# The combined input weight read in two wide sweeps instead of one column block after the other

## The edit

w_in is read in sweeps over its rows. Slot a is one row block of the columns 0 to 4159 (cq, ckv, k_rope, za, ub, zb; runs of 16,640 bytes). Then come row blocks of the columns from gate_lr on, each in two halves: g (rank, zc, gate columns; runs of 14,400 bytes) and h (the rest of the gates; 14,336 bytes). So all projections of a sweep accumulate side by side in different banks. The steps of latent attention and of pooling stand between the row blocks of the second sweep, with the small weights (pool, uq, uk, uv) placed in the stream there. qk and vc keep their slots; qk now stands alone, right after the second sweep. The three gates are kept in SBUF until their branches.

```diff
-SLOTS = {"za": (8, 2, WIDTH), "zb": (8, 2, WIDTH), "zc": (8, 2, WIDTH), "ub": (8, 2, WIDTH), "vc": (8, 2, WIDTH), "qk": (8, 2, 2 * LORA),
-         "ckv": (4, 4, LORA), "cq": (4, 4, LORA), "small": (1, KT, SMALL), "uq": (4, 1, HEADS * QW), "uk": (2, HEADS // 2, LORA),
-         "uv": (2, 2, WIDTH), "pool": (1, 2 * GROUPS, 256), "out": (8, 2, D)}
+A_COLS = C_QC
+G_COLS = G_RANK + WIDTH + D + NCOL
+H_COLS = 2 * D - NCOL
+SLOTS = {"a": (KT, 1, A_COLS), "g": (KT, 1, G_COLS), "h": (KT, 1, H_COLS), "qk": (8, 2, 2 * LORA), "vc": (8, 2, WIDTH), "uq": (4, 1, HEADS * QW),
+         "uk": (1, HEADS, LORA), "uv": (2, 2, WIDTH), "pool": (1, 2 * GROUPS, 256), "out": (8, 2, D)}
...
-STREAM = (_all("za") + _mixed("ckv", "zb") + _all("small") + _all("cq") + _all("uq") + _all("uk") + _all("ub") + _all("uv")
-          + _all("pool") + _mixed("qk", "zc")
-          + [s for name in ("gate1", "branch1", "vc", "gate0", "branch0", "gate2", "branch2", "out") for s in _all(name)])
+STREAM = (_all("a") + _gates(0, 3) + _all("pool") + _all("uq") + _gates(3, 5) + _all("uk") + _gates(5, 10) + _all("uv")
+          + _gates(10, KT) + [s for name in ("qk", "branch1", "vc", "branch0", "branch2", "out") for s in _all(name)])
...
+            for kt in range(KT):
+                first, end = kt == 0, kt == KT - 1
+                w = slot("a", kt)[:, 0]
+                w_z = w[:, A_ZA:].rearrange("p (s n) -> p s n", s=3)
+                for tb in range(TB):
+                    tokens = hT[:, kt, tb * P:(tb + 1) * P]
+                    mm(bank[tb], tokens, w[:, LORA:2 * LORA], start=first, stop=end)
+                    mm(bank[KR_BANKS[tb]][:, 0:ROPE], tokens, w[:, A_KROPE:A_ZA], start=first, stop=end)
+                for j in range(G4):
+                    mm(bank[2][group(j), 0:P], h_own[:, kt, :], w[:, j * P:(j + 1) * P], start=first, stop=end)
+                for j in range(G4):
+                    mm(bank[4][group(j), :].rearrange("p (s n) -> p s n", s=2), h_own[:, kt, :], w_z[:, 0:3:2, j * 256:(j + 1) * 256],
+                       start=first, stop=end)
+                for j in range(G4):
+                    last = mm(bank[5][group(j), 0:256], poolT[:, kt, group(j)], w_z[:, 1, j * 256:(j + 1) * 256], start=first, stop=end)
+                last.then_inc(slot_used, 1)
+                if kt < R_END // NCOL:
+                    spread_rows(kt)
...
+            def gates_and_zc(first_kt, end_kt):
+
+                for kt in range(first_kt, end_kt):
+                    first, end = kt == 0, kt == KT - 1
+                    w = slot("g", kt)[:, 0]
+                    mm(bank[LR_BANK][0:G_RANK, 0:SEQ], w[:, 0:G_RANK], hT[:, kt, :], start=first, stop=end)
+                    for j in range(G4):
+                        mm(bank[ZC_BANK][group(j), 0:256], h_own[:, kt, :], w[:, G_ZC + j * 256:G_ZC + (j + 1) * 256], start=first, stop=end)
+                    for c in range(3 * G4):
+                        if c == G4 + 1:
+                            last.then_inc(slot_used, 1)
+                            w = slot("h", kt)[:, 0]
+                        at = G_GATES + c * NCOL - (G_COLS if c > G4 else 0)
+                        last = mm(bank[GATE_BANKS[c // G4]][group(c % G4), :], h_own[:, kt, :], w[:, at:at + NCOL], start=first, stop=end)
+                    last.then_inc(slot_used, 1)
```

More of the change, by code:

```diff
@@ L60 @@
 C_GATES = C_ZC + WIDTH
+N_IN = C_GATES + 3 * D
 RING = 22528
@@ L65, with _gates @@
 PAIRED = ("branch0", "branch1", "branch2", "out")
-SLOTS = {"za": (8, 2, WIDTH), "zb": (8, 2, WIDTH), "zc": (8, 2, WIDTH), "ub": (8, 2, WIDTH), "vc": (8, 2, WIDTH), "qk": (8, 2, 2 * LORA),
-         "ckv": (4, 4, LORA), "cq": (4, 4, LORA), "small": (1, KT, SMALL), "uq": (4, 1, HEADS * QW), "uk": (2, HEADS // 2, LORA),
-         "uv": (2, 2, WIDTH), "pool": (1, 2 * GROUPS, 256), "out": (8, 2, D)}
+A_COLS = C_QC
+G_COLS = G_RANK + WIDTH + D + NCOL
+H_COLS = 2 * D - NCOL
+A_KROPE, A_ZA, A_UB = C_KROPE, C_ZA, C_UB
+G_ZC, G_GATES = G_RANK, G_RANK + WIDTH
+SLOTS = {"a": (KT, 1, A_COLS), "g": (KT, 1, G_COLS), "h": (KT, 1, H_COLS), "qk": (8, 2, 2 * LORA), "vc": (8, 2, WIDTH), "uq": (4, 1, HEADS * QW),
+         "uk": (1, HEADS, LORA), "uv": (2, 2, WIDTH), "pool": (1, 2 * GROUPS, 256), "out": (8, 2, D)}
 for _n in range(3):
-    SLOTS[f"gate{_n}"], SLOTS[f"branch{_n}"] = (16, 1, D), (4, 2, D)
+    SLOTS[f"branch{_n}"] = (4, 2, D)
 def _all(name):
     return [(name, k) for k in range(SLOTS[name][0])]
-def _mixed(name, other):
-    per = SLOTS[other][0] // SLOTS[name][0]
-    return [s for k, slot in enumerate(_all(name)) for s in (slot, *_all(other)[k * per:(k + 1) * per])]
-STREAM = (_all("za") + _mixed("ckv", "zb") + _all("small") + _all("cq") + _all("uq") + _all("uk") + _all("ub") + _all("uv")
-          + _all("pool") + _mixed("qk", "zc")
-          + [s for name in ("gate1", "branch1", "vc", "gate0", "branch0", "gate2", "branch2", "out") for s in _all(name)])
+def _gates(first, end):
+    return [(name, k) for k in range(first, end) for name in ("g", "h")]
+STREAM = (_all("a") + _gates(0, 3) + _all("pool") + _all("uq") + _gates(3, 5) + _all("uk") + _gates(5, 10) + _all("uv")
+          + _gates(10, KT) + [s for name in ("qk", "branch1", "vc", "branch0", "branch2", "out") for s in _all(name)])
 AT = {slot: n for n, slot in enumerate(STREAM)}
@@ L197, in trunk_kernel @@
         glaT = h_all[:, 0:KT * P].rearrange("p (k t) -> p k t", k=KT)
-        gate, merged, mergedT = (h_all[:, KT * P + n * NCOL:KT * P + (n + 1) * NCOL] for n in range(3))
+        merged, mergedT = (h_all[:, KT * P + n * NCOL:KT * P + (n + 1) * NCOL] for n in range(2))
         head_mem = sb("head_mem", [P, 4 * WIDTH])
@@ L201, in trunk_kernel @@
         q_lat, q_latT, mix_latT, soft = (head_mem[:, n * WIDTH:(n + 1) * WIDTH] for n in range(4))
+        gates = [head_mem[:, n * NCOL:(n + 1) * NCOL] for n in range(3)]
         q_lat = q_lat.rearrange("p (m c) -> p m c", m=2)
@@ L383, in _ @@
             pe.wait_ge(rows_landed, 32)
             pe.wait_ge(poolT_done, 4)
-            pe.wait_ge(za_done, 1)
[L386 to L395, removed]
@@ L396, in _ @@
-            spread_rows(4)
-            pe.wait_ge(zb_silu, 1)
[L400 to L404, removed]
+            for kt in range(KT):
[16 more added lines that the diff above has]
+                    spread_rows(kt)
@@ new lines, in turn @@
+            def turn(dst, src, ready, at, done):
+                pe.wait_ge(ready, at)
+                for n in range(2):
+                    last = nc.tensor.transpose(dst[:, n * P:(n + 1) * P], src.rearrange("p (c t) -> p t c", t=2)[:, n], ident)
+                last.then_inc(done, 1)
+            def gates_and_zc(first_kt, end_kt):
[12 more added lines that the diff above has]
+                    last.then_inc(slot_used, 1)
@@ L426, in _ @@
-            for tb in range(TB):
-                last = mm(bank[4][0:G_RANK, SEQ + tb * P:SEQ + (tb + 1) * P], kr_lr[:, tb, ROPE:SMALL], ident, start=True, stop=True)
-            last.then_inc(small_turned, 1)
+                last = mm(bank[0][0:ROPE, tb * P:(tb + 1) * P], k_rope[:, tb].rearrange("p s f -> p (s f)"), ident, start=True, stop=True)
+            last.then_inc(kr_turned, 1)
             pe.wait_ge(cq_done, 1)
             nc.tensor.transpose(bank[1][:, 0:P], cq_tok, ident).then_inc(cq_turned, 1)
-            pe.wait_ge(smallT_done, 2)
@@ L434, in _ @@
[L434 to L438, removed]
+            for n in range(2):
+                last = nc.tensor.transpose(bank[2][:, n * P:(n + 1) * P], pooled[:, n * P:(n + 1) * P], ident)
+            last.then_inc(pooled_turned, 1)
+            gates_and_zc(2, 3)
@@ L440, in _ @@
+            pe.wait_ge(pooledT_done, 1)
+            w = slot("pool", 0)
+            for kt in range(2):
+                for g in range(GROUPS):
+                    last = mm(bank[2][group(g), 0:256], pooledT[:, kt, group(g)], w[:, 2 * g + kt, :], start=kt == 0, stop=kt == 1)
+            last.then_inc(slot_used, 1)
             pe.wait_ge(cqT_done, 1)
-            project("uq", bank[3], 2 * QW, lambda kt, j: cqT[:, kt, :])
+            pe.wait_ge(krT_done, 1)
+            project("uq", bank[0], 2 * QW, lambda kt, j: cqT[:, kt, :])
@@ L443, in _ @@
+            gates_and_zc(3, 4)
             pe.wait_ge(q_rope_done, 2)
             for m in range(2):
-                nc.tensor.transpose(bank[2][:, m * P:(m + 1) * P], q_tok[:, m, 0:NOPE], ident)
+                nc.tensor.transpose(bank[1][:, m * P:(m + 1) * P], q_tok[:, m, 0:NOPE], ident)
             for m in range(2):
-                last = mm(bank[2][0:ROPE, (2 + m) * P:(3 + m) * P], q_rope[:, m].rearrange("p s f -> p (s f)"), ident, start=True, stop=True)
+                last = mm(bank[1][0:ROPE, (2 + m) * P:(3 + m) * P], q_rope[:, m].rearrange("p s f -> p (s f)"), ident, start=True, stop=True)
@@ L448, in _ @@
             last.then_inc(q_turned, 1)
+            turn(bank[2], yb, yb_done, 1, yb_turned)
+            gates_and_zc(4, 5)
```

(124 more changed lines are left out.)

206 lines of the change are left out of this document (80 added, 126 removed).

## The computation

```python
def hybrid_layer(x, ...):                    # x: (1, 256, 2048) float32
    h = rmsnorm(x, norm_g)
    proj = h @ w_in                          # w_in: (2048, 13392) float32
    (c_q, c_kv, k_rope, z_a, u_b, z_b, q_c, k_c, v_c, gate_lr, z_c, gates) = split(
        proj, (512, 512, 64, 1024, 1024, 1024, 512, 512, 1024, 16, 1024, 3 * 2048))
    y_a = mla_branch(c_q, c_kv, k_rope, ..., mla_w_uq, mla_w_ukv, cos, sin) * silu(z_a)
    y_b = pool_branch(u_b, pool_w, pool_scale) * silu(z_b)
    y_c = gla_branch(q_c, k_c, v_c, gate_lr, gla_w_gate, gla_b_gate, gla_norm) * silu(z_c)
    p = einsum('bsnw,nwd->bsnd', stack([y_a, y_b, y_c], 2), w_branch)   # w_branch: (3, 1024, 2048)
    g = sigmoid(gates + b_merge)             # (1, 256, 3, 2048)
    return x + sum(g * p, 2) @ w_out         # w_out: (2048, 2048)
# a last rmsnorm follows
```

## Baseline

| what | before |
|---|---|
| time, median of 3 runs | 514.74 us (514.67 to 515.6) |
| profiled execution: its own time | 509.83 us |
| its span, slowest core | 508.0 us (cores 502.1 to 508.0) |
| TensorE matmuls busy | 339.1 us (67%) |
| VectorE, ScalarE, GpSimd busy | 37.6, 34.6, 31.0 us |
| HBM read | 162.41 MB, 320 GB/s over the span |
| chain that ended last | issue 42%, DMA 36%, TensorE 12%, SyncE's queue 7% |
| granted TensorE clock, mean, core 2 | 0.733 |

### Its profile

How to read it: one execution, slowest core, us unless ns; L and a number is a source line. 1 busy time by engine, 2 the same in 40 slices (tenths; PEclk the granted TensorE clock), 3 DMA queues, 4 the chain that set the end, 5 groups by cost and what they waited for, 6 DMA issues and landing times.

```text
span 508.0 us, 5147 instructions; the slowest of 8 cores (502.1 to 508.0 us)
## 1 busy us (share of the span) xinstructions
PE 339.1 (67%) x2350; PEld 135.5 (27%) x2350; DVE 37.6 (7%) x82; ACT 34.6 (7%) x68; POOL 31.0 (6%) x79
## 2 busy tenths in 40 slices
PE   0787999858969888566594466666565664565555
PEld 0752445823446555200070110000000000011100
DVE  0230000243020000100020000000010000010000
ACT  3310002042200000100000000000000000000000
POOL 0785000000000000000000000000000000000000
PEclk9995999985899999855588755555575555667756
DMA  7999999999999999999999999999999999999970
GB/s 221 319 327 313 318 330 321 314 334 335 321 319 327 325 328 337 339 335 341 334 347 329 327 340 336 337 343 346 342 335 339 340 336 343 343 347 346 343 249 28
DMA packets 30600, 163.01 MB, mean 321 GB/s; under 512 B 2521, under 2 KB 3678, under 8 KB 21358
## 3 DMA queue, kind: packets, MB, share of 16 engines
q1 hardware_dynamic: 30096, 162.41, 95.8%
q10 hardware_dynamic: 482, 0.27, 0.2%
HBM read 162.41 MB, written 0.26 MB: 320 GB/s over the span
## 4 chain that ended last, share of the span: by engine, by line
issue 42%; DMA 36%; PE 12%; SPq 7%; ACT 2%; DVE 1%; POOL 0%; POOLq 0%
DMA ring<-w_in_dram 32%; SPq L319 6%; PE bank L391 6%; DMA ring<-pool_w_dram 4%; PE bank L343 2%; PE bank L457 1%; PE bank L539 1%; PE bank L380 1%; ACT row_all L635 0%; DVE logit L774 0%; POOL stat L890 0%; ACT L653 0%; ACT junk L642 0%; DVE head_mem L777 0%; PE bank L519 0%
## 5 line engine op out<-in xcount | busy, mean ns | idle before, releaser
L343 PE MATMUL bank<-ring,h_own 128*32 128x256 f32 (+2 forms) x896 | 117.8, 645 | 65.2 <-DMA ring<-w_in_dram 65.2
L343 PEld LDWEIGHTS bank<-ring,h_own 128*32 128x32 f32 x896 | 24.0, 122 | 155.1 <-DMA ring<-w_in_dram 141.4
L343 PE MATMUL bank<-ring,h_all 128*32 128x256 f32 (+1 forms) x256 | 39.4, 760 | 30.3 <-DMA ring<-w_out_dram 17.8
L391 PE MATMUL bank<-ring,h_all 128*128 128x512 f32 x64 | 31.1, 643 | 2.5 <-DMA ring<-w_in_dram 2.5
L539 PE MATMUL bank<-h_all,ring 128*128 128x256 f32 x128 | 30.8, 395 | 0.0
L539 PEld LDWEIGHTS bank<-h_all,ring 128*128 128x128 f32 x128 | 24.5, 196 | 4.9 <-issue 1.8
L343 PEld LDWEIGHTS bank<-ring,h_all 128*32 128x32 f32 x256 | 9.0, 147 | 59.4 <-DMA ring<-w_out_dram 28.0
L343 PE MATMUL bank<-ring,ycT 128*32 128x512 f32 x64 | 13.5, 990 | 11.4 <-DMA ring<-w_branch_dram 11.4
L363 PE MATMUL bank<-rstd_diag,x_tok 128*128 128x128 f32 x64 | 10.2, 337 | 15.9 <-DVE rstd_diag L715 15.9
L343 PE MATMUL bank<-ring,yaT 128*32 128x512 f32 x64 | 13.2, 970 | 11.2 <-DMA ring<-w_branch_dram 11.2
L391 PEld LDWEIGHTS bank<-ring,h_all 128*128 128x128 f32 x64 | 12.8, 205 | 20.7 <-issue 19.9
(11 more groups left out here) (173 smaller groups left out, 197.9 us busy)
## 6 DMA issues: line engine op xcount, KB each, us to landing
ring<-w_in_dram SPq DMA_DIRECT2D x104, 1024.0 KB, 25.1
ring<-w_branch_dram SPq DMA_DIRECT2D x12, 2048.0 KB, 32.3
ring<-w_out_dram SPq DMA_DIRECT2D x8, 2048.0 KB, 27.4
ring<-mla_w_uq_dram SPq DMA_DIRECT2D x4, 768.0 KB, 17.7
x_tok<-x_dram SPq DMA_DIRECT2D x2, 1024.0 KB, 9.3
ring<-mla_w_ukT_dram SPq DMA_DIRECT2D x2, 1024.0 KB, 22.0
ring<-mla_w_uv_dram SPq DMA_DIRECT2D x2, 1024.0 KB, 24.4
ring<-pool_w_dram SPq DMA_DIRECT2D x1, 1024.0 KB, 22.8
```

Of the source, the lines that this page charges most:

```text
L343: last = mm(dst[group(j), 0:width], stationary(kt, j), w[:, t, j * width:(j + 1) * width], start=kt == 0 and not opened, stop=kt == n * kt ...
L391: last = mm(bank[tb], hT[:, kt, tb * P:(tb + 1) * P], w[:, t, :], start=kt == 0, stop=kt == KT - 1)
```

## Forecast, written ahead of the run

The prediction took weight reads to bound the kernel, at rates set by contiguous run length. Gains of 6.6 us (first sweep), 1.2 (zc) and 0.9 (gates) summed to 8.7 us less: 506 us, range 502 to 511.

## On the chip

The kernel now needs 1.8% less time.

The changed kernel takes 506.29 us (median of 4 runs, 505.81 to 506.93) against 515.17 us of the kernel before on the same chip: a ratio of 0.9824, 95% interval 0.9801 to 0.9848, or 8.9 us less.

The account below looks back on a forecast made before the run.

Parts of the forecast that it names:

- The kernel is bound by its reads: Whole kernel: weight reads bind, DMA engines busy 0.99 to 1.01 of the time, TensorE mostly waits for slots.
- The columns of the first sweep gain 6.6 us: First sweep, 34.1 MB: from 320 GB/s (106.5 us) to 341 (99.9 us) by longer runs, 6.6 us less.
- zc gains 1.2 us and the gates 0.9 us: Second sweep: 8.4 MB of zc from 325 to 341 GB/s, 50.3 MB of gates from 339 to 341.
- The gates' own term: Gate reads, 50.3 MB: from 339 to 341 GB/s by longer runs, 0.9 us less.
- Other transfers keep their rates and the tail stays: Query/key, vc, branches and output keep runs and rates; the tail after the last slot stays as it is.
- a bubble of 1 or 2 us: Start of the kernel: only five wide slots fit, which may cost 1 or 2 us.
- TensorE falls about 9 us behind during query/key: Eight query/key slots: 4.3 us each against 3.2 us of transfer; the ring's 34 us absorb the some 9 us lag.
- the forecast 4.3: Query/key, standing alone: TensorE needs 0.64 + 3.65 = 4.3 us a slot, against 3.2 us of transfer.
- The rival forecast, 521 us: Clock 0.50 through query/key: 8.6 us slots, over 40 us behind, ring full, DMA idle some 15 us; slower: chance 0.08.

## Afterwards

### Why the prediction was right, and which of its steps were not

The main cause of the measured outcome is the length of the contiguous runs in which w_in is read. With the changed kernel's order and slots kept, two transfers of about 1 MB a slot took 506.9 us with whole rows of 14 to 16.6 KB and 518.0 us with runs of 3.6 to 4.2 KB; the kernel before took 513.9 us beside them. So the longer runs are worth 11.1 us in this order of the work. That is more than the whole gain, since the short-run kernel also cuts the gates, which came in 8 KB runs before.

For the first sweep alone the account is finer. Its transfers took 108.8 us in the kernel before, 106.7 us in the new order with runs of 4.2 KB, and 102.8 us with runs of 16.6 KB. So 3.9 of the 6.0 us gained there are the step from 4 to 16.6 KB, shown by an edit of nothing else. The other 2.1 us are not shown to have one cause. The kernel before also had runs of 2 KB (the columns ckv and cq) in that stage: in the two quarters of its bytes that hold nearly all of them it moved 314 and 315 GB/s against 321 and 323 with runs of 4.2 KB, and in the last quarter, nearly all of it in 4 KB runs, 321 against 321. That fits the 2 KB runs. But the first quarter, of 4 KB runs too, came at 310 against 314, and the order of the columns changed as well; no run parts these.

Point by point:

- The kernel is bound by its reads, and no other engine fills the gaps. Right. The DMA share is 0.99 to 1.01 in nearly every stretch of both traces, and the sum of the transfer times fell by 7.7 us where the cores' mean span fell by 8.0.
- The columns of the first sweep gain 6.6 us by going from 2 and 4 KB runs to one of 16.6 KB. Right in direction and, by luck, nearly in size: 108.8 us became 102.8, and with the runs cut to 4.2 KB in this sweep alone the kernel took 510.5 us, 4.2 more. The two rates were both too high: 320 to 341 GB/s was forecast, 34.2 MB in 108.8 us is 314 and 34.1 MB in 102.8 us is 332. The two errors cancel. The first comes from a profiled execution that was quick for this kernel (509.8 us, the next one 514.2; the quick one has 319 GB/s in this stage). The second is the step that was mis-sized: the rate of another tensor with 16 KB runs, the branches, was carried over to the rows of w_in. They did not reach it: the first quarter of the sweep came at 320 GB/s, the other three at 335 to 336, and the branches in the same trace at 337 to 339. A slot of a branch is one unbroken stretch of memory, a slot of w_in is 128 rows that lie 53,568 bytes apart; whether that is the reason no run tells.
- zc gains 1.2 us and the gates 0.9 us. Not settled. Qk, zc and the gates took 203.7 us before and 202.0 after, 1.7 us less; but in the first profile of the kernel before they took 201.2. The gates' own term is near nothing: three gates in 8 KB runs took 151.1 us for 50.3 MB, 333 GB/s (149.5 us and 337 GB/s in the first profile), and the whole second sweep in runs of about 14.4 KB (58.9 MB in 176.1 us) 334 GB/s. For zc an estimate from the rates, 319 GB/s for qk with zc before and 334 for the second sweep, gives 26.3 us before and 25.1 after, the 1.2 us forecast. So what gain can be seen comes from the former 2 and 4 KB runs, and going from 8 to 14.4 KB brought nothing that these traces can tell from scatter.
- Other transfers keep their rates and the tail stays. Right within half a us each: branches and vc 100.1 and 100.5 us, w_out 52.2 and 52.0, and what lies outside the transfers 10.8 and 10.5 us (the mean span less the sum of transfers).
- At the start only five wide slots fit, so a bubble of 1 or 2 us may come. It did not: the stretch where the sixth slot has to wait for the first to be used (36 to 46 us) shows 333 and 337 GB/s. TensorE took up the first slot at 30.7 us, and used it in 4.0 us by the chain, before the fifth had landed (45.9 us).
- TensorE falls about 9 us behind during query/key, and the ring absorbs it. Right for the slowest core, too small for a core with a lower clock. On the slowest core the last query/key slot had landed at 346.9 us; TensorE began it 8 us later and started its last matmul at 358.7, 12 us after the landing. A slot took 0.57 + 3.65 us there at the full clock against the forecast 4.3. On another core (core 3), whose clock stood at 0.77 to 0.83, the slot landed at 345.2 us, TensorE began it 17 us later, and the last matmul started at 367.2, 22 us after the landing. The rate was 331 to 337 GB/s on both meanwhile, so the 34 us that the ring holds were enough.
- The rival forecast, 521 us, needed a clock of 0.50 through query/key, since the clock had stood at 0.50 in the gate stage of the kernel before. That did not come: on the slowest core the clock is 0.72 to 0.86 in the second sweep and 1.00 from 327 to 360 us; on core 3 it is 0.77 to 0.83 through query/key. The side-by-side sweep gave TensorE more matmuls per us than a single gate had (168 in 48 us to 267 in 52 us, against 160 in 51 us); that this is the reason was not tested. A slot at half the clock would have taken 8.6 us by the forecast; the longest on these two cores took 6.4 (0.75 + 5.62). The 521 us do not follow from the forecast's own terms either: 43 us of lag against 34 us of ring leave 9 us of idle time, not 15, so about 515 us.

### What to carry to other kernels

When the DMA engines are busy from end to end, look at bytes per us stage by stage and beside them at the length of the contiguous runs: here runs of 2 to 4.2 KB of w_in gave 310 to 331 GB/s by stage, 8 KB 331 to 339, the rows of 14 to 16.6 KB 331 to 334, and the branches 336 to 344. The step that paid was the one out of 2 and 4 KB runs; from 8 KB on nothing more could be measured. Reading whole rows of a wide matrix and accumulating all of its column blocks side by side makes runs long without moving a byte more; it is paid for in PSUM banks and in ring room (five slots of 2.1 MB in place of eleven of 1 MB), and needs a look at any stage where compute is slower than its transfers, here 12 to 22 us from a slot's landing to its last use, against 34 us of ring. The rate read on one tensor was a little too high for another one with runs as long (341 against 332 GB/s here), so it is worth reading more than one before it goes into a sum.

### What the runs showed of the hardware that was not expected

Transfers to 32 neighbouring partitions at a time ran at 215 to 216 GB/s with all the engines busy, against 333 to 335 for transfers of whole rows to 64 alternate partitions. The length of the run was the same in both. Splitting each wide slot by blocks of 32 partitions cost 152 us on top of 506 in this kernel; splitting it by alternate partitions cost nothing that could be measured.

The size of a packet alone may not be what sets the rate. The rows of mla_w_uv are 4 KB each and follow on one another in memory. In 4 KB packets its 2.1 MB took 6.3 us, 332 GB/s, in the kernel whose w_in slots came in four transfers of 3.6 to 4.2 KB runs at 319 to 320 GB/s. In the other kernels, the one with blocks of 32 partitions apart, it was 325 to 337 GB/s. The stretch is short (6.0 to 6.7 us by core), so this is a hint and no more.

The 16 parts of a slot do not land together. In the changed kernel the last slot's first part landed 4.7 to 8.2 us before its last one, depending on the core, and in the two profiles of the kernel before 4.8 to 10.2 us. TensorE can use the slot only when the last part is there. Which engines are late, and why, the traces were not made to say.

The packets of w_in itself differ by a few per cent in rate, for which no run here gives the reason: in the changed kernel's trace (core 2) the mean rate of one engine was 21.0 GB/s in packets of 16,640 bytes, 20.6 in those of 14,400 and 21.5 in those of 14,336, and 21.5 for 16,384 bytes of the branches and w_out. Whether the start of a row in memory matters there was not tried.
